# The RWKV-7 scan with another order of its period on three engines, and one wait set on an earlier copy

### Which function is being tuned?

```python
def wkv_scan(state, r, w, k, v, a, b, reverse):
    def step(s, inp):
        r_t, w_t, k_t, v_t, a_t, b_t = inp
        sa = jnp.einsum('bhij,bhj->bhi', s, a_t)
        s = s * w_t[:, :, None, :] + sa[..., None] * b_t[:, :, None, :] + v_t[..., None] * k_t[:, :, None, :]
        return s, jnp.einsum('bhij,bhj->bhi', s, r_t)
    ...
    state, y = lax.scan(step, state, tuple(tm(t) for t in (r, w, k, v, a, b)), reverse=reverse)
    return state, jnp.swapaxes(y, 0, 1)
```

### What does the change do?

ACT's `first_n` is split into `first_at` (the copy of AT) and the rest, each with a count of its own, and `first_mt1` on DVE waits for the count of the second AT copy (`at1`) instead of the last NG copy (`n1`). On ACT, the copy of R (`r`) goes ahead of the first products' copies, and the two exponentials (`exps`) go ahead of the first SA copy (`sa`). On DVE the second masking of the products (`first_x` with d = 1) goes ahead of `second_m16`. On TensorE the level 8 (`l(j, b, 8)`) goes ahead of the first output products (`y`). No instruction is added or taken away, and no shape is changed.

```diff
--- before.py
+++ after.py
@@ -1680,7 +1680,7 @@
 REG = {"r": 0, "st": 128, "sa": 256}
 PA = {"g0": 1, "g1": 2, "u1": 3, "l2": 4}
 PB = {"l4": 1, "l8": 2, "l16": 3, "t32": 4, "mt32": 5}
-AA = {"n0": 2, "n1": 4, "u1": 5}
+AA = {"at0": 1, "n0": 2, "at1": 3, "n1": 4, "u1": 5}
 AB = {"l2": 1, "l4": 2, "l8": 3, "l16": 4, "xt": 5}
 DA = {"x0": 1, "mt1": 2, "m1": 3, "w2": 4, "tt2": 5, "x1": 6}
 DB = {"w4": 1, "tt4": 2, "w8": 3, "tt8": 4, "w16": 5, "tt16": 6, "m16": 7, "t32": 8}
@@ -1955,9 +1955,11 @@
                 ge(act, op_ready, count("operands", j, cc - 2, 2))
                 act.activation(E3[s][:], cum[s][:], ACT.Exp, scale=DECAY).then_inc(exp_ready, 1)
 
-            def first_n(j, cc, d):
+            def first_at(j, cc, d):
                 act.wait_ge(pa, count("first", j, cc, PA[f"g{d}"]))
                 act.activation(AT[par(cc)][:, pos(2 * d):pos(2 * d) + 2, :], gall(0, 0, 1), ACT.Copy).then_inc(aa, 1)
+
+            def first_n(j, cc, d):
                 n = 3 if is_lat(cc) else 2
                 act.activation(gout(NG[lng(cc)], d, 1, n), gall(0, 1, n), ACT.Copy).then_inc(aa, 1)
 
@@ -1995,17 +1997,20 @@
                 A_, B_, Q_ = c + 2 >= 0 and (ahead or c + 2 < NCH), c + 1 >= 0 and (ahead or c + 1 < NCH), c >= 0
                 if B_:
                     second_xu(j, c + 1, 2)
-                if A_:
-                    first_n(j, c + 2, 0)
                 if Q_:
                     r(j, c, 0)
+                if A_:
+                    first_at(j, c + 2, 0)
+                    first_n(j, c + 2, 0)
+                if ahead or c + 3 < NCH:
+                    exps(j, c + 3)
+                if Q_:
                     sa(j, c, 0)
                 if B_:
                     second_xu(j, c + 1, 4)
                 if A_:
+                    first_at(j, c + 2, 1)
                     first_n(j, c + 2, 1)
-                if ahead or c + 3 < NCH:
-                    exps(j, c + 3)
                 if Q_ and is_lat(c):
                     y(j, c, 0)
                 if B_:
@@ -2056,7 +2061,7 @@
 
             def first_mt1(j, cc):
                 s = par(cc)
-                v.wait_ge(aa, count("act_first", j, cc, AA["n1"]))
+                v.wait_ge(aa, count("act_first", j, cc, AA["at1"]))
                 v.copy_predicated(flat(XU1[:, 0]), mask[:, 0:256], flat(AT[s][:])).then_inc(da, 1)
 
             def first_m1(j, cc):
@@ -2129,11 +2134,9 @@
                 if A_:
                     first_w2(j, c + 2)
                     first_tt2(j, c + 2)
+                    first_x(j, c + 2, 1)
                 if B_:
                     second_m16(j, c + 1)
-                if A_:
-                    first_x(j, c + 2, 1)
-                if B_:
                     second_t32(j, c + 1)
                 if Q_:
                     state(j, c, 1)
@@ -2349,10 +2352,10 @@
                 if Q_:
                     r_state(j, c, 0)
                     b_state(j, c, 0)
+                if B_:
+                    l(j, b, 8)
                 if lat:
                     y(j, c, 0)
-                if B_:
-                    l(j, b, 8)
                 if A_:
                     u1(j, a)
                 if Q_:
```

### What did one profiled run look like?

How to read it: one execution, slowest core, us unless ns; L and a number is a source line. 1 busy time by engine, 2 the same in 40 slices (tenths; PEclk the granted TensorE clock), 3 DMA queues, 4 the chain that set the end, 5 groups by cost and what they waited for, 6 DMA issues and landing times. The chain is left out here.

```text
span 2088.0 us, 57496 instructions
## 1 busy us (share of the span) xinstructions
PE 1972.9 (94%) x24716; PEld 1295.4 (62%) x24716; DVE 1118.1 (54%) x2139; ACT 754.6 (36%) x2059; POOL 570.4 (27%) x733
## 2 busy tenths in 40 slices
PE   7999999999999999999989699999999999999698
PEld 3556655445454445454434389889998988999343
DVE  4534333214575576004252277667776766776674
ACT  3211111124325652221001255455555555555332
POOL 1112111013203431001112254535444444544011
PEclk9999999999999999999999899999999999999899
DMA  9200100730014776554642333453333434333742
GB/s 354 108 21 20 41 20 1 302 141 31 21 33 132 199 206 163 182 164 156 213 143 91 101 89 103 120 152 89 102 98 95 104 97 105 91 102 79 235 151 92
DMA packets 269790, 247.77 MB, mean 119 GB/s; under 512 B 92769, under 2 KB 226145, under 8 KB 266082
## 3 DMA queue, kind: packets, MB, share of 16 engines
q1 hardware_dynamic: 269538, 244.09, 38.4%
HBM read 164.32 MB, written 79.69 MB: 117 GB/s over the span
## 5 line engine op out<-in xcount | busy, mean ns | idle before, releaser
L1019 PE MATMUL ps<-xt,w_slab 128*128 128x512 f32 (+1 forms) x800 | 297.5, 525 | 0.0
L1019 PEld LDWEIGHTS ps<-xt,w_slab 128*128 128x128 f32 x800 | 148.3, 190 | 146.3 <-issue 122.6
L2211 PE MATMUL ps<-XU,TT_second 64*64 64x128 f32 (+1 forms) x3840 | 228.7, 255 | 9.4 <-issue 4.9
L1903 POOL TENSOR_TENSOR bk<-feat,growth 128x256 f32<-128x256 f32 x160 | 113.6, 731 | 349.6 <-ACT growth L1956 349.6
L2211 PEld LDWEIGHTS ps<-XU,TT_second 64*64 64x64 f32 x3840 | 187.0, 134 | 21.0 <-issue 9.4
L2048 DVE COPY_PREDICATED W<-mask,ps 128x128 f32<-128x128 int32 x400 | 128.4, 321 | 110.4 <-PE ps L2211 61.7
L2176 PE MATMUL ps<-ar,bk 64*64 64x192 f32 (+1 forms) x1280 | 130.4, 316 | 16.9 <-POOL ar L1919 14.4
L645 PE MATMUL ps<-h,fgo 128*128 128x512 f32 x320 | 141.9, 598 | 2.4 <-PEq L202 2.4
L2179 PE MATMUL ps<-ar,bk 64*64 64x192 f32 (+1 forms) x1280 | 131.9, 324 | 0.1
L1560 PE MATMUL ps<-w_last,gated 128*128 128x512 f32 x256 | 115.0, 608 | 2.2 <-DVE gated L1651 2.2
L2088 DVE STREAM_TRANSPOSE TT_second<-W 128x256 f32<-128x256 f32 x240 | 106.9, 445 | 8.3
(11 more groups left out here) (305 smaller groups left out, 4373.1 us busy)
## 6 DMA issues: line engine op xcount, KB each, us to landing
feat<-feature_scratch SPq DMA_DIRECT2D x160, 256.0 KB
feature_scratch<-k_feats SPq DMA_DIRECT2D x64, 320.0 KB, 5.2
feature_scratch<-k_feats SPq DMA_DIRECT2D x24, 640.0 KB, 6.8
k_feats<-in_modw SPq DMA_DIRECT2D x8, 1536.0 KB, 7.5
w_slab<-in_rwin SPq DMA_DIRECT2D x24, 512.0 KB, 6.7
V<-v_token_scratch SPq DMA_DIRECT2D x320, 32.0 KB, 2.6
fgo<-in_modw SPq DMA_DIRECT2D x8, 1024.0 KB, 9.7
fw_slab<-in_fwin SPq DMA_DIRECT2D x16, 512.0 KB, 4.4
```

The lines of the kernel that those rows point to most:

```text
L1019: mm = pe.matmul(ps[:, bank, 0:n], (w1t if i is None else w[:, i % 2])[:, k, :], src[:, k, a:a + n], start=k == 0, stop=k == KT - 1)
L1903: g.tensor_tensor(d4(bk[s][:, :, slot, :]), fe(every, lo, 768), d4(E3[s][:]), ALU.mult).then_inc(op_ready, 1)
L2211: mm = pe.matmul(lev(5)[o, x, b, :], TT_second[o, b, :], XU[s][o, x, b, :], start=True, stop=True)
```

### How fast was the old version?

| | |
|---|---|
| median of three runs (lowest to highest) | 2094.04 us (2090.71 to 2099.54) |
| the profiled execution, its time and its span | 2090.14 us, 2088.0 us |
| busy over the span: PE (TensorE matmuls), DVE, ACT, POOL (GpSimd) | 94%, 54%, 36%, 27% |
| busy from 1100 to 1900 us, inside the scan: PE, DVE, ACT, POOL | 747.62, 519.24, 400.05, 357.23 us |
| granted TensorE clock from 1100 to 1900 us, share of full speed | 0.99 |
| one matmul of a level of the second part, in to out (L2211, mean) | 255 ns |
| one exponential of 128 x 256 on ACT (L1954, L1956, mean, 1300 to 1700 us) | 422 ns, 420 ns |

### Did it help?

The kernel needs nearly the same time, 0.44% more.

| | before | after |
|---|---|---|
| median (lowest to highest), 22 runs of each | 2091.09 us (2085.32 to 2100.92) | 2099.48 us (2092.94 to 2108.81) |
| the profiled execution's span | 2088.0 us | 2098.6 us |

The ratio of after to before is 1.0044, 95% interval 1.0033 to 1.0054: slower by 0.44%, some 9 us, where 19 to 22 us less had been forecast.

A forecast was written before the change was run, and what follows sets the result against it. TensorE was taken to set the scan's pace, busy 747.62 of 800 us. 2094 - 22 (wait before u1) - 2 (feature waits) = 2070 us, stated as 2072 us for a possible level 8 wait; range 2056 to 2090 us.

The forecast's parts named there:

- The step that failed: On DVE, predicated copy and the transpose behind it would start and end 0.27 us earlier with the new wait.
- The gain itself: Ahead of u1 on TensorE, about 0.3 us lost per period; nearly 0.27 us returns, 21.6 us over 80 periods.
- The AT copy rather than the NG copy: DVE waits 0.72 us before u1 for ACT's NG copy, which it does not read; 31.7 us over 44 periods.
- The reservation that the earlier level 8 might wait for its XU copy: On TensorE, level 8 may wait a little for its XU copy, so 2072 us instead of 2070 us.
- The waits for features: DVE's 7.5 us of feature waits in 44 periods would partly go as GpSimd runs ahead, perhaps 2 us.
- The way to slower that was named: On ACT, exponentials (twice 0.42 us) delay SA copy and state products 0.4 us per period: about 2104 us; slower 0.07.

### Why was the prediction wrong?

**The main cause of the slowdown.** The predicated copy at the head of the first factor became longer, because the same change lets GpSimd run its products over it. The step that failed is the one that took the copy's 0.45 us as fixed and only moved its start, by 0.27 us. The start did move by that much. But the earlier exponentials also released GpSimd's two `bk` products earlier: they had begun 0.65 us after the copy's start and now begin 0.93 us ahead of it. The copy went from 451 ns to 753 ns in the mean over 80 periods, and its usual 0.80 us is 0.35 us more, which is more than the 0.27 us won. With GpSimd's products held until the copy has ended and the rest of the change in place, the copy took 449 ns and the time went from 1.0044 to 0.9992 of the kernel before: the overlap costs about 0.5%, some 11 us. With the exponentials put back instead, the ratio was 0.9997.

In 77 of the 80 periods the copy began while a `bk` product was running. In 76 of these it ended 298 to 308 ns after the end of that product, whether 181 or 643 ns of the product were left (the other began 101 ns before that end and took 448 ns): the copy was held until the product was done, and not slowed in proportion. The copy reads a mask and AT, both in SBUF. DVE's other predicated copies, which take their data from PSUM, kept their mean of 321 ns, although 289 of them ran beside a GpSimd instruction in either kernel, and the transpose right behind the long copy kept its 445 ns. On the other side, GpSimd's product next in line rose from 686 to 864 ns. The Trainium skill's page "SBUF — State Buffer" says, in "SBUF: two separate sides", that DVE and GpSimd share one pair of ports under an exclusive lock, which a DVE operation with two SBUF inputs needs as well against a GpSimd operation that reads SBUF. The trace agrees in which operations grew: the copy from two SBUF inputs by 302 ns, the copies from PSUM not at all. That ports are what was locked is the page's account; the runs show the holding.

**The gain itself was far too large.** The forecast multiplied 0.27 us by 80 periods to 21.6 us, taking a wait that TensorE is spared as time off the end. The wait was spared: without the overlap, TensorE's losses between blocks (time without a new matmul where one kind of matmuls follows another) fell from 51.0 to 34.6 us (products held) or 31.3 us (exponentials back), and undisturbed periods fell from 8.89 to about 8.63 us, by 0.26 us, as forecast. But only 22 of the 79 distances from one copy to the next lie at 8.61 to 8.65 us, and both kernels took the time of before. Most of what came back stood inside blocks, where nothing is waited for: stops there grew from 17.6 to 29.4 and 33.7 us. These stops lie at one place in every 256 instructions of TensorE and end 1.1 to 1.6 us after the end of a 16 KB load of its program. The kernel before did not hide these borders wholly either; faster periods meet them more often (26 stops inside blocks before, 41 and 45 in these two kernels). Leaving out products that had taken no time of their own, 5% of TensorE's program, took 11 us off the kernel with the exponentials back and 4 us off the kernel before, so that a difference of 7.6 us appeared between two kernels that had been equal. That the loads swallow part of the gain is shown; that they swallow all of it is not: by the traces another 4 us (products held) and 6 us (exponentials back) went into distances between matmuls that are too short for either sum, and what lengthened these is not known.

The page "Runtime: NRT & Kernel Launch" of the Trainium skill says in "Instruction fetch mechanics" that programs are refilled in blocks of 16 KiB, 256 instructions, and that crossing a border is mostly hidden. The trace agrees with the size of a block, 256 instructions, and by count: in the kernel before 128 of 158 borders were passed without a stop of over 0.2 us. It differs on the cost, since the stops there add up to 17 us of a scan of some 725 us, with single ones of 2.3 us, and the measurement decides.

**What the forecast had right, and what was small.** The AT copy rather than the NG copy was what the wait needed: with that one wait changed and all orders kept, the kernel took 0.9971 (0.9955 to 0.9987) of the time before, 6 us less. That is the right direction at about a quarter of the size. The losses between blocks fell there by 19 us and those inside rose by only 2 us, but the traced scan became only 7.5 us shorter: some 10 us went into distances between matmuls that are too short for either sum, and why is not known. The reservation that the earlier level 8 might wait for its XU copy was justified: the gaps of over 0.17 us between the state products and a level grew from 4.0 us in 15 to 8.4 us in 31 periods, and that copy ended them. The waits for features shrank as said, from 7.5 to 3.9 us between 1300 and 1700 us, and are not seen in the time.

**The way to slower that was named.** The prediction suspected the exponentials, but by a delay of the SA copy on ACT. That did not happen: in a period of the timeline after the change it starts 0.03 us after the end of its products, against 0.04 us in one of before, and with GpSimd held back the early exponentials cost nothing. They hurt on another engine, through what they release.

**Left open.** Why the whole change without the overlap is no better than the one new wait alone (0.9992 against 0.9971; the intervals overlap) was not tried apart. Its stops inside blocks are larger (29.4 against 19.9 us), but what in the new orders causes that is not known. Nor is it shown how much of the gain the loads took and how much the short distances.

### What carries over to other kernels?

Before an operation is moved earlier, follow what it releases on engines that look idle, and check whether that work will then run beside an operation on the critical path that reads the same memory: a duration from the old profile holds only for the old neighbours. A wait removed from the leading engine is an upper bound of the gain; add up its stops without a releaser too ("issue"), and if they sit at a fixed count of instructions, the length of the program is the next limit. Moving one wait, and nothing else, gave more here than the whole reordering.

### What did the runs show of the hardware?

- A predicated copy on DVE of 128 x 256 from two SBUF inputs took 451 ns alone and up to 969 ns where GpSimd was multiplying in SBUF at the same time. In the changed kernel, where it began with 181 to 643 ns of a GpSimd product left, it ended some 300 ns after that product's end. GpSimd's product behind it rose from 686 to 864 ns.
- TensorE's program came in loads of 16 KB, one for 256 instructions, some 4.4 us apart in the scan and about 1.1 us long each. No border of 256 instructions in the scan was passed, in any trace, earlier than 1.1 us after the end of its load. Stops of up to 2.3 us in the kernel before stood at these borders while no semaphore was waited for; its granted clock was at full speed from 1215 to 1915 us but for 3.4 us at half, which began 0.5 us after the longest stop had ended. Leaving out 32 of some 550 instructions per latent period, which took no time of their own, was worth 0.2 to 0.5%.
